# Third pass and channel mixing of a hybrid encoder layer merged into one block of instructions

### What is the reference?

```python
h = rms_norm(x, g_pre_mix[l]) * (1.0 + sc_m) + sh_m
y = token_mixer(h, ...)
x = x + gt_m * rms_norm(y, g_post_mix[l])
h = rms_norm(x, g_pre_ffn[l]) * (1.0 + sc_f) + sh_f
y = conv_ffn(h, w_up[l], w_dw_ffn[l], b_dw_ffn[l], w_down[l])
x = x + gt_f * rms_norm(y, g_post_ffn[l])
```

### What was edited?

The two blocks become one, over one list from `last_schedule`. Its four changes: the four `nrm` of tile 0 come behind `comb` 0, 2, 4 and 6 of the last slot; each of the last four `out` comes behind one of `up` 0 to 3; the buffers of the channel mixing are laid over those of the third pass, piece by piece as these come free, with `up` weights in 22 pieces of 512 KB loaded in six groups and down weights in 22 of 256 KB; and the bf16 copy of `w_up` in DRAM is laid out in those 22 pieces. It is written by 16 DMAs after blocks 3 to 18, each of 128 rows and half of the columns, in runs of 128 values; `w_down` is cast after blocks 19 and 21. `GF` stays in SBUF. `x2n` lies over `crep`, the third `acc` over `GP`, the second `h2T` over two `xres`.

```diff
-GS, AS, CS, FS = glu_schedule(), att_schedule(), gate_schedule(), ffn_schedule()
...
+def last_schedule():
+
+
+    gates, ffn = gate_schedule(), ffn_schedule()
+    tail = [u for u in gates if u[0] == "out" and u[1] == NS - 1]
+    order = []
+    for u in gates:
+        if u in tail:
+            continue
+        order.append(u)
+        if u[0] == "comb" and u[1] == NS - 1 and u[2] % 2 == 0:
+            order.append(("nrm", 0, u[2] // 2))
+    for u in ffn[4:]:
+        order.append(u)
+        if tail and u[0] == "up":
+            order.append(tail.pop(0))
+    return order
+
+
+GS, AS, CS = glu_schedule(), att_schedule(), last_schedule()
...
-    gf_d = nc.dram_tensor("gfs", [128, D], F32, kind="Internal").ap()
     ut_d = nc.dram_tensor("uts", [NS, 128, 4, TS], BF16, kind="Internal").ap()
-    wupb_d = nc.dram_tensor("wupb", [D, 2 * DFF], BF16, kind="Internal").ap()
+    wupb_d = nc.dram_tensor("wupb", [22, 128, 8, 2, 128], BF16, kind="Internal").ap()
...
+            NPR = 26
+            h2T = [sb(p2, "h2T0", [128, 8, TS], BF16)[:],
+                   xbuf[:, 0:2, :].rearrange("p a b -> p (a b)").bitcast(BF16).rearrange("p (c n) -> p c n", c=8)]
+            acc = [sb(p2, "acc%d" % i, [128, 2, TS], F32) for i in range(2)]
+            acc.append(GP[:].rearrange("p (h n) -> p h n", h=2))
...
+            UPG = [(0, 4), (4, 8), (8, 10), (10, 14), (14, 18), (18, 22)]
+            wup = pieces(flat["wa2"], 2048)
+            for i in range(2):
+                wup += pieces(flat["hC"][i], 2048) + [flat["aC"][i], flat["uC"][i]]
+                if i == 0:
+                    wup += pieces(flat["yT"], 2048)
+            wup += pieces(flat["wg"], 2048)
+            wup = [t.rearrange("p (c h n) -> p c h n", c=8, h=2) for t in wup]
+            wdn = pieces(flat["wo"], 1024) + pieces(flat["yT1"], 1024) + pieces(flat["xbuf"], 1024)
+            pr = (pieces(flat["gbuf"], 512) + pieces(flat["obuf"], 512))[:NPR]
...
+                def load_up(g):
+                    for c in range(*UPG[g]):
+                        sp.dma_start(out=wup[c], in_=wupb_d[c]).then_inc(*l_up[g].tick(c))
+
+                def load_xr(st):
+                    n = XUSE[st]
+                    if n >= 2:
+                        prev = XUSES[n - 2]
+                        if prev[0] == "dn":
+                            sp.wait_ge(*s_xr[n % 2].at(n - 2))
+                        else:
+                            sp.wait_ge(*n_xn.at(prev[1], prev[2]))
+                    j = 4 * st[1] + st[2]
+                    sp.wait_ge(*s_x1[j % 3].at(j))
+                    sp.dma_start(out=xr[n % 2][:], in_=x1_d[j * 128:(j + 1) * 128, :]).then_inc(*l_xr[n % 2].tick(n))
...
+                        if j == NB - 1:
+
+                            sp.wait_ge(*o_pe.at(j))
+                            sp.wait_ge(*s_x1[2].at(NB - 3))
+                            for i in range(22):
+                                sp.dma_start(out=wdn[i], in_=wdnb_v[:, i, :]).then_inc(*l_dn[i // 16].tick(i))
+                    elif k == "ada" and (a, b) == (2, 1):
...
+                    elif k == "gate" and a == NS - 1 and b == 0:
+                        sp.wait_ge(*ad_row.at(5, 1))
+                        load_xr(XUSES[0])
+                        load_xr(XUSES[1])
+                        sp.wait_ge(*c_up.at(15))
+                        sp.wait_ge(*c_dn.at(1))
+                        load_up(0)
+                    elif k == "gate" and a == NS - 1 and b == 1:
+                        sp.wait_ge(*cb_pe.at(NS - 2, 7))
+                        load_up(1)
+                    elif k == "up" and a == 0 and b == 0:
+                        sp.wait_ge(*o_pe.at(NB - 5))
+                        load_up(2)
+                        sp.wait_ge(*cb_pe.at(NS - 1, 7))
+                        for g in (3, 4, 5):
+                            load_up(g)
+                    elif k in ("dn", "nrm"):
+                        n = XUSE[(k, mt, c)]
+                        if k == "nrm":
+                            sp.wait_ge(*n_xn.at(mt, c))
+                            if mt == 1 and c == 0:
+                                sp.wait_ge(*s_x1[0].at(NB - 2))
+                                sp.wait_ge(*s_x1[1].at(NB - 1))
+                            sp.dma_start_transpose(out=h2T[mt % 2][:, :, c * 128:(c + 1) * 128],
...
+                        if 3 <= j < 19:
+                            dc, half = (j - 3) // 2, (j - 3) % 2
+                            pool.dma_start(out=wupb_d[:, :, dc, half, :].rearrange("c p n -> p c n"),
+                                           in_=wup_d[dc * 128:(dc + 1) * 128, half * DFF:(half + 1) * DFF].rearrange(
+                                               "p (c n) -> p c n", n=128)).then_inc(*c_up.tick(j - 3))
+                        if j in (19, 21):
+                            i = (j - 19) // 2
...
+                    elif k == "up":
+                        n = 22 * mt + c
+                        if c == 0:
+                            pe.wait_ge(*n_h.at(mt, 3))
+                        if mt == 0:
+                            pe.wait_ge(*l_up[group_of(c)].at(UPG[group_of(c)][1] - 1))
+                        for half in range(2):
+                            if n >= 2:
+                                pe.wait_ge(*tap2.at(n - 2, half))
+                            else:
+                                pe.wait_ge(*tg_act.at(62 + n))
+                            for dc in range(8):
```

538 lines of the change are left out of this document (245 added, 293 removed).

### What did one profiled run look like?

How to read it: one execution, slowest core, us unless ns; L and a number is a source line. 1 busy time by engine, 2 the same in 40 slices (tenths; PEclk the granted TensorE clock), 3 DMA queues, 4 the chain that set the end, 5 groups by cost and what they waited for, 6 DMA issues and landing times. The chain is left out here.

```text
span 2628.4 us, 35102 instructions; the slowest of 8 cores (2603.8 to 2628.4 us)
## 1 busy us (share of the span) xinstructions
PE 1961.3 (75%) x10548; PEld 874.7 (33%) x10548; DVE 1456.7 (55%) x2712; ACT 1034.3 (39%) x1877; POOL 454.7 (17%) x610
## 2 busy tenths in 40 slices
PE   0555477737757345999998703898989898989898
PEld 0222133313323112444443301343434343434343
DVE  3465625636536452444453303858585867676775
ACT  1223256526745342333332202535353535444442
POOL 2000265473533610000000000000000000000000
PEclk9777788868978657999999856999999999999999
DMA  9675226636775379584588574111111121212111
GB/s 204 138 202 128 72 68 131 114 59 134 139 142 108 63 133 211 135 168 117 170 163 138 129 231 128 49 65 49 64 49 65 49 77 37 77 45 75 46 49 49
DMA packets 332968, 280.72 MB, mean 107 GB/s; under 512 B 255088, under 2 KB 293360, under 8 KB 328816
## 3 DMA queue, kind: packets, MB, share of 16 engines
q1 hardware_dynamic: 305312, 218.19, 31.4%
q0 software_dynamic: 27472, 60.30, 14.3%
HBM read 210.79 MB, written 68.16 MB: 106 GB/s over the span
## 5 line engine op out<-in xcount | busy, mean ns | idle before, releaser
L1298 PE MATMUL ps_all<-sb_h2T,sb_wup 128*128 128x512 bf16 x2816 | 634.3, 386 | 168.9 <-DVE sb_h2T L1387 99.3
L1298 PEld LDWEIGHTS ps_all<-sb_h2T,sb_wup 128*128 128x128 bf16 x2816 | 276.8, 99 | 521.8 <-issue 211.1
L1314 PE MATMUL ps_all<-sb_wdn,sb_pr 128*128 128x512 bf16 x1408 | 308.8, 379 | 0.4 <-DVE sb_pr L1369 0.4
L756 ACT ACTIVATE sb_P<-sb_sc,sb_mn 128x640 bf16<-128x640 f32 (+4 forms) x256 | 200.5, 792 | 222.5 <-DMA sb_PT<-sb_P 147.2
L1350 ACT ACTIVATE sb_acc<-ps_all,sb_colv 128x512 f32<-128x512 f32 x352 | 272.1, 773 | 0.4 <-issue 0.2
L846 DVE CUSTOM_DVE_ANT_0 sb_sc<-ps_all,sb_nbias 128x640 f32<-128x640 f32 (+4 forms) x256 | 196.4, 777 | 130.3 <-ACT sb_P L756 75.1
L1397 DVE SCALAR_TENSOR_TENSOR sb_acc<-ps_all,sb_colv,sb_acc 128x511 f32<-128x511 f32 x352 | 250.8, 743 | 20.1 <-ACT sb_acc L1350 17.9
L1402 DVE SCALAR_TENSOR_TENSOR sb_acc<-ps_all,sb_colv,sb_acc 128x510 f32<-128x510 f32 x352 | 245.6, 739 | 0.0
L1022 PE MATMUL ps_all<-sb_hC,sb_R 128*128 128x512 bf16 x1024 | 234.2, 382 | 12.9 <-DMA sb_hC<-hTs 12.9
L406 PE MATMUL ps_all<-sb_hT,sb_wglu 128*128 128x512 bf16 x512 | 129.2, 420 | 134.1 <-DVE sb_hT L448 134.1
L704 PE MATMUL ps_all<-sb_KT,sb_QT 64*128 64x512 bf16 (+3 forms) x224 | 76.2, 340 | 160.1 <-DVE sb_mn L846 159.5
(11 more groups left out here) (126 smaller groups left out, 2239.6 us busy)
## 6 DMA issues: line engine op xcount, KB each, us to landing
sb_xr<-x1s SPq DMA_DIRECT2D x64, 512.0 KB, 3.6
sb_xa<-x SPq DMA_DIRECT2D x32, 512.0 KB, 5.8
sb_xres<-x SPq DMA_DIRECT2D x32, 512.0 KB, 4.2
x1s<-sb_xres SPq DMA_DIRECT2D x32, 512.0 KB, 4.9
out<-sb_xr SPq DMA_DIRECT2D x32, 512.0 KB, 2.6
sb_R<-w_ada POOLq DMA_DIRECT2D x12, 1024.0 KB, 20.1
wupb<-w_up POOLq DMA_DIRECT2D x4, 2816.0 KB, 28.8
hTs<-sb_hT SPq DMA_DIRECT2D x8, 1024.0 KB, 5.1
```

Source lines behind the costliest of these rows:

```text
L756: act.activation(out=P[n % NP][:, 0:n1 + n2], in_=sc[n % NSC][:, 0:n1 + n2], func=AF.Exp, scale=-1.0, bias=mn[:, b:b + 1]).then_inc(*P_act ...
L1298: mm = pe.matmul(bank(2 * (n % 2) + half), lhsT=wup[:, dc, cch * 128:(cch + 1) * 128], rhs=h2T[mt % 2][:, dc, :], start=(dc == 0), stop=(d ...
L1314: mm = pe.matmul(bank(4 + 2 * (c % 2) + half), lhsT=pr[(22 * mt + cc) % NPR][:, c * 128:(c + 1) * 128], rhs=wdn[:, cc, half * 512:(half + ...
```

### How fast was the old version?

| | us |
|---|---|
| median of 3 runs | 2640.45 (2630.17 to 2713.32) |
| the profiled execution | 2630.23 |
| span of its slowest core, from first to last instruction | 2628.4 |
| PE busy | 1961.3 (75%) |
| DVE busy | 1456.7 (55%) |
| ACT busy | 1034.3 (39%) |

### What was predicted before the run?

The seam was taken as bound by a chain through one PSUM pair, then weight transfers. Span 2628.4 - 124.0 + 2 + 1 - 3 = 2504 us, with 1.8 added 2506 us; range 2488 to 2562.

### What happened to the run time?

The edit saved 4.7% of the run time.

| | before | after |
|---|---|---|
| device time, us: median of 4 runs each, lowest to highest | 2636.16, 2630.17 to 2713.32 | 2559.37, 2507.61 to 2732.61 |
| ratio of the undisturbed runs, 95% interval | | 0.9527, 0.9477 to 0.9577 |
| profiled execution: time, span | 2630.2, 2628.4 | 2511.34, 2509.5 |
| spans of its eight cores | 2603.8 to 2628.4 | 2492.1 to 2509.5 |

Two of the four runs after were disturbed (one die at a lower clock in one, both in the other), which is why the median stands 50 us above the two others, 2507.61 and 2511.34. The forecast was 2506 us; the change is worth 4.7%.

The account below looks back on a forecast made before the run.

Parts of the forecast that it names:

- the mark: Small fix of up unit 4, after which both kernels have the same program left: 1639.94 before, 1515.9 forecast.
- less 2 and 1, plus 3: Corrections to 124.0 us: 2 for late x blocks, 1 for a clock drop at up 0, 3 gained around the casts.
- part 3: At the seam, 14 chunk loads ahead of x blocks 30 and 31 in SP's queue cost 2 us, range 0 to 12.
- Last norm: At the seam, after combine (7,6): up 0 can start at 1478.6, with TensorE waiting 2.2 us.
- Interleaving: Last `out` and first `up` units at the seam: each further pair takes 7.1 us on VectorE, 6.9 on TensorE.
- Casts: Third pass, blocks 3 to 18: 60 ns a 256 B packet, 10.6 us a cast, no backlog within 13.8 us a block.
- The rival of double cost: 256 B cast writes cost double, 120 ns a packet: 162 us lost, 2668 us; chance 0.05.
- What casts cost elsewhere: Third pass: the w_ada wait goes, 6.4 us gained; w_down's stall stays, only earlier, 3 us subtracted; net gain 3.
- part 6: SP's wait for both sets of casts at gate (7,0) is hidden, as long as casts are under 25 us late.
- 15 us in hand: Second w_down cast ends near 1405, SP reaches gate (7,0) near 1420; about 10 us more until ScalarE needs a transposition.
- three signs of being wrong: SP waiting for casts at the last slot, VectorE waiting for `xbuf`, or third-pass pitch above 13.8 us from block 3.
- The likeliest case: Whole kernel: the forecast itself, 2506 us, own range 2490 to 2525, chance 0.60.

Follow-up runs that it names:

- Run 2: The changed kernel with the four norms of tile 0 behind the last gate instead of among the last gates; ratio to before 0.9630, lowest time 2533.34 us.
- Run 1: The changed kernel with the four last `out` ahead of `up` 0 again; ratio to before 0.9615, lowest time 2529.55 us.
- Run 5: The changed kernel with the load of x block 30 ahead of the 14 up-weight chunks; ratio to before 0.9568, lowest time 2516.24 us.
- run 10: The changed kernel with the last eight up-weight chunks issued behind the store of block 29; ratio to before 0.9536, lowest time 2512.24 us.
- run 4: The changed kernel with each of the 16 w_up casts issued twice, the second into a spare DRAM tensor; ratio to before 0.9928, lowest time 2617.25 us.
- run 3: The kernel before with only the casts and up-weight chunk layout changed, old order and two blocks kept; ratio to before 0.9937, lowest time 2614.61 us.
- run 6: The changed kernel with the first two x1 loads at gate (5,0) instead of (7,0); ratio to before 0.9534, lowest time 2506.75 us.

### Why was the prediction right, and where a step missed?

**The size.** Forecast gain on the mark 124.0 us, less 2 and 1, plus 3: 124 net. The mean stretch lost 118.7. The 5.3 us between have three parts, counted to and from VectorE's last operation of combine (7,6). From there to the mark, before took 169.9 us on core 3, from which the forecast was made, but 167.2 in the mean of the cores: 2.8. After took 50.8 where the forecast had 48.9 (1515.9 + 2 + 1 - 1470.02): 1.9, from the x block of part 3. Ahead of it, 2.4 us were gained for the 3 forecast: 0.6. The time came close by luck too. The slowest core lost 118.9 us of span, 2628.4 to 2509.5 (2504 forecast), of which 4.9 lie ahead of anything that the change touches: its first gate came at 1011.2, that of before's slowest at 1016.1. So the instants of the two traces are compared here only after this shift is taken out.

1. *Last norm:* right. Up 0 starts 8.6 us after the start of combine (7,6)'s last operation (mean of the cores), as in the forecast (1478.6 - 1470.02), with a wait of 1.88 us for 2.2. Run 2 showed its price, 20.8 us on this version.
2. *Interleaving:* right, pairs of 7.4 us for 7.1. The 0.3 comes from VectorE's idle time of 0.50 ahead of the small multiply, which I had not counted. Run 1 priced the order at 21.8 us. The clock held at up 0 and all through the pairs, so the 1 us put down for it was not lost. It fell only at unit 6, which starts where the mark is, after the 3.16 us wait behind the late x block (6 matmuls in 2.72 us), and not after the 2.43 us one at unit 5.
3. *Up weights in chunks:* the mechanism right, its size too low. Counted from up 0, the x load of block 30 was wanted after 26.0 us (26.1 forecast) and landed after 32.1 (30.4), so VectorE waited 6.30 us and the pitch of block 31 grew by 5.0, where I took 2 (kept 0 to 12). This is the term of the sum that was furthest off. Run 5 showed that both x blocks are behind the chunks, run 10 that moving the last eight chunks frees both.
4. *Casts:* right, and cheaper than taken. 0.599 of 16 x 55 us over 11341 packets is 46 ns each, for the 60 I took between 36 and 79; in 1150 to 1164 us, with a w_ada load beside them, it was 0.882 x 16 x 14 / 3063 = 64 ns. Landing 11.6 us in the median, within 13 (two beside a w_ada load took 18.6 on core 3); no pitch from 8 to 22 is over 13.8. The pass's own traffic comes out of rows 7 as 4.6 us a block and not 4.4, which changes nothing. The Trainium skill ("DMA: Bandwidth & Descriptors", Specifications) states a read-modify-write below 512 B, from which I had estimated twice the cost. The trace does not bear the doubling out: 46 ns against the 36 that 22 KB packets would make, and at most 1.8 times, 64 ns, beside a w_ada load. The rival of double cost was sized fairly: at twice 46 ns its own formula gives (16.2 + 4.4 - 13.8) x 16 - 25 = 84 us lost, run 4 measured 109, with double reads as well.
5. *What casts cost elsewhere:* the w_ada part was right (6.5 us for 6.4, and run 3 has it alone). The other term, "I subtract 3 us" for the stall of w_down's own, came out at 4.3 (blocks 23 to 26: 74.2 us for 69.9). Its size was near, its reason was not. With the same w_down casts and no norm in these blocks, they take 67.8 us (run 3) and 68.7 (run 2), and with the norms but early x1 loads 66.2 (run 6). The moved stall thus costs no more than the old one; what was lost comes from part 6.
6. *Queue waits at gate (7,0):* **this is the step that missed.** The wait for casts is hidden as forecast (SP never waits for them), but the step asked only about casts. SP got there at 1422, which is 411 us after the first gate for the 404 forecast (1420 - 1016.1), since a store of x1 issued at 1373.76 had held it for 35 us. Behind the same place stand the first norm's x1 loads, which ScalarE then awaited for 11.8 us, VectorE for 11.4 and TensorE for 4.34:

```profile
1422.29 1.41 SPq L1076 DMA_DIRECT2D sb_rbuf<-x1s  x2
...
1429.01 1.06 ACT L1339 ACTIVATE sb_crep<-sb_rbuf 128x1024 bf16<-128x1024 f32 x1 [11.83 <-DMA sb_rbuf<-x1s]
```

Run 6 took them out: 7.9 us. "15 us in hand" was true of the casts, and of nothing else in the queue. The sum had nothing for these 7.9 us, and 3 for a stall that did not grow; the two errors offset each other in part, which is luck.

Of the three signs of being wrong, SP's wait for the casts did not come. The other two did: VectorE waited for `xbuf` (15.7 and 6.3 us), and pitches over 13.8 stood at blocks 23, 24 and 27. Before had such a wait and such pitches too, so these signs could not tell a wrong forecast from a right one.

The likeliest case held: the terms that missed are small against the 124 us of the seam, and in part they cancel.
